# Moving weight splits and one pair of transposes in the static schedule of an eight-core attention layer

### Which function is being tuned?

```python
proj = jnp.einsum('bsd,de->bse', x, w_in)
q, k, v, g = jnp.split(proj, 4, axis=-1)
...
z = jnp.einsum('bhqd,bhkd->bhqk', qb, kb).astype(jnp.float32) * scale
log_1mb = jnp.where(past, jax.nn.log_sigmoid(-z), 0.0)
rev_cs = lax.cumsum(log_1mb, axis=log_1mb.ndim - 1, reverse=True)
log_w = jax.nn.log_sigmoid(z) + rev_cs - log_1mb
w = jnp.where(past, jnp.exp(log_w), 0.0)
...
y = jnp.einsum('bse,ed->bsd', o * jax.nn.silu(g), w_out)
return layer_norm(DEEPNORM_ALPHA * x + y, ln_g, ln_b)
```

### What does the change do?

Only the list of steps changes; no instruction is added or removed. The transposes of pair 0's second chunk go from behind value tile 6 to ahead of pair 1's scores. The splits of units 0 and 1 of duo 1's Q and gate go ahead of pair 1's second chunk, no longer behind it. The split of value tile 6 goes behind the transposes of pair 0's third chunk. Units 0 and 1 of the second value group are split right behind the first group, and units 2 and 3 one place further forward each; with the list, the order of the loads through the raw buffers changes. The split of K's second half goes ahead of K's copy for pairs 3, 4 and 7, and pair 5's K is split behind the first tile of the second value group.

```diff
--- before.py
+++ after.py
@@ -124,25 +124,24 @@
               *tile(0, 2), ("qg", 0, 2), ("qg", 0, 3), v_tile(0, 3)[0], ("turn_qg", 0, 0), ("q_read", 0, 0), *v_tile(0, 3)[1:],
               ("v_read", 0, 3), ("z", 0, 0), ("z", 0, 1), ("turn_qg", 1, 0), *v_tile(0, 4),
               ("k_read", 1, 0), ("v_read", 0, 4), ("z", 0, 2), ("k_read", 1, 1), ("q_read", 1, 0), *tile(0, 5),
-              *turn(0, 0), ("z", 1, 0), ("z", 1, 1), *qg_splits(1, 0, 1), *tile(0, 6), *turn(0, 1), ("z", 1, 2), ("qg", 1, 0), ("qg", 1, 1),
-              *turn(0, 2), *v_tile(0, 7), *qg_splits(1, 2, 3), ("v_read", 0, 7)]
-
-    steps += [("k", 2, (0, 0)), ("qg", 1, 2), ("qg", 1, 3), *values(0), ("gate", 0, 0), *qg_splits(2, 0),
+              *turn(0, 0, 1), ("z", 1, 0), *qg_splits(1, 0, 1), ("z", 1, 1), *v_tile(0, 6), *turn(0, 2), ("v_read", 0, 6),
+              ("z", 1, 2), ("qg", 1, 0), ("qg", 1, 1), *v_tile(0, 7), *qg_splits(1, 2, 3), ("v_read", 0, 7), ("split_w", 1, (V_, 0))]
+
+    steps += [("k", 2, (0, 0)), ("qg", 1, 2), ("qg", 1, 3), ("split_w", 1, (V_, 1)), *values(0), ("gate", 0, 0), *qg_splits(2, 0),
               ("k", 2, (0, 1)), ("k_read", 2, 0), *turn(1, 0), ("turn_qg", 2, 0), ("q_read", 2, 0), ("k", 2, (1, 0)),
-              *turn(1, 1, 2), *qg_splits(2, 1), k_split(3, 0), ("k", 2, (1, 1)), ("k_read", 2, 1), *values(1), ("gate", 1, 0),
-              k_split(3, 1), ("z", 2, 0)]
+              *turn(1, 1, 2), *qg_splits(2, 1), k_split(3, 0), ("k", 2, (1, 1)), k_split(3, 1), ("k_read", 2, 1), *values(1),
+              ("gate", 1, 0), ("z", 2, 0)]
 
     steps += [("z", 2, 1), ("k", 3, (0, 0)), ("z", 2, 2), ("k", 3, (0, 1)), ("k_read", 3, 0),
-              *turn(2, 0), ("turn_qg", 3, 0), ("q_read", 3, 0), ("k", 3, (1, 0)), *turn(2, 1, 2), ("split_w", 1, (V_, 0)),
-              ("qg", 2, 0), ("qg", 2, 1), k_split(4, 0), *qg_splits(2, 2), ("k", 3, (1, 1)), ("k_read", 3, 1),
-              *qg_splits(2, 3), *values(2), ("gate", 2, 0), k_split(4, 1), ("z", 3, 0)]
-
-    steps += [("qg", 2, 2), ("z", 3, 1), ("qg", 2, 3), ("z", 3, 2), ("split_w", 1, (V_, 1)), ("k", 4, (0, 0)),
+              *turn(2, 0), ("turn_qg", 3, 0), ("q_read", 3, 0), ("k", 3, (1, 0)), *turn(2, 1, 2),
+              ("qg", 2, 0), ("qg", 2, 1), k_split(4, 0), *qg_splits(2, 2, 3), ("k", 3, (1, 1)), k_split(4, 1), ("k_read", 3, 1),
+              *values(2), ("gate", 2, 0), ("z", 3, 0)]
+
+    steps += [("qg", 2, 2), ("z", 3, 1), ("qg", 2, 3), ("z", 3, 2), ("split_w", 1, (V_, 2)), ("k", 4, (0, 0)),
               ("k", 4, (0, 1)), ("k_read", 4, 0), *turn(3, 0), ("turn_qg", 4, 0), ("q_read", 4, 0), ("k", 4, (1, 0)),
-              *turn(3, 1, 2), ("split_w", 1, (V_, 2)), ("k", 4, (1, 1)), ("k_read", 4, 1), *values(3), ("gate", 3, 0),
-              ("split_w", 1, (V_, 3)), *split(5, K_), ("z", 4, 0)]
-
-    steps += [*v_tile(1, 0), ("z", 4, 1), ("z", 4, 2), ("v_read", 1, 0), *qg_splits(3, 0, 1), *tile(1, 1), *tile(1, 2),
+              *turn(3, 1, 2), ("split_w", 1, (V_, 3)), ("k", 4, (1, 1)), ("k_read", 4, 1), *values(3), ("gate", 3, 0), ("z", 4, 0)]
+
+    steps += [*v_tile(1, 0), ("z", 4, 1), ("z", 4, 2), ("v_read", 1, 0), *split(5, K_), *qg_splits(3, 0, 1), *tile(1, 1), *tile(1, 2),
               *turn(4, 0, 1), *tile(1, 3), *turn(4, 2), ("turn_qg", 5, 0), ("q_read", 5, 0), ("k", 5, (0, 0)),
               ("k", 5, (0, 1)), ("k_read", 5, 0), ("k", 5, (1, 0)), ("k", 5, (1, 1)), ("k_read", 5, 1), *split(6, K_),
               ("qg", 3, 0), ("qg", 3, 1), *qg_splits(3, 2, 3), *tile(1, 4), ("z", 5, 0), ("z", 5, 1), *tile(1, 5),
@@ -151,8 +150,8 @@
 
     steps += [("k", 6, (0, 0)), ("split_wo", 2, 0), *values(4), ("gate", 4, 0), ("split_wo", 3, 0), ("k", 6, (0, 1)),
               ("k_read", 6, 0), *turn(5, 0), ("k", 6, (1, 0)), *turn(5, 1, 2), k_split(7, 0), ("split_wo", 4, 0),
-              ("k", 6, (1, 1)),
-              ("k_read", 6, 1), *values(5), ("gate", 5, 0), k_split(7, 1), ("z", 6, 0)]
+              ("k", 6, (1, 1)), k_split(7, 1),
+              ("k_read", 6, 1), *values(5), ("gate", 5, 0), ("z", 6, 0)]
 
     steps += [("z", 6, 1), ("k", 7, (0, 0)), ("z", 6, 2), ("k", 7, (0, 1)), ("k_read", 7, 0), *turn(6, 0),
               ("turn_qg", 7, 0), ("q_read", 7, 0), ("split_wo", 5, 0), ("k", 7, (1, 0)), *turn(6, 1, 2), ("z", 7, 0),
```

### What did one profiled run look like?

How to read it: one execution, slowest core, us unless ns; L and a number is a source line. 1 busy time by engine, 2 the same in 40 slices (tenths; PEclk the granted TensorE clock), 3 DMA queues, 4 the chain that set the end, 5 groups by cost and what they waited for, 6 DMA issues and landing times.

```text
span 274.1 us, 3384 instructions; the slowest of 8 cores (271.5 to 274.1 us)
## 1 busy us (share of the span) xinstructions
PE 259.8 (95%) x1246; PEld 215.2 (79%) x1246; DVE 173.4 (63%) x261; ACT 134.8 (49%) x254; POOL 28.0 (10%) x38
## 2 busy tenths in 40 slices
PE   8899999999977999999999999999999999999990
PEld 8568888888855888887888887888888888888870
DVE  0355795138836616799598795243575556899865
ACT  2474754154632516766638761334433645677430
POOL 1440000000000003050050400000000021500200
PEclk9999999999995999999999999999999999999997
DMA  5999982600004552220244254000502222214302
GB/s 103 283 347 245 328 273 82 151 1 1 2 0 74 79 153 64 91 77 2 77 135 173 87 145 142 12 2 0 169 22 79 65 88 77 81 75 148 122 0 77
DMA packets 9087, 28.32 MB, mean 103 GB/s; under 512 B 1008, under 2 KB 1904, under 8 KB 9072
## 3 DMA queue, kind: packets, MB, share of 16 engines
q1 hardware_dynamic: 9072, 28.12, 35.1%
HBM read 27.59 MB, written 0.52 MB: 103 GB/s over the span
## 4 chain that ended last, share of the span: by engine, by line
PE 77%; DVE 9%; DMA 7%; ACT 3%; issue 2%; SPq 1%; DVEq 0%; ACTq 0%
PE ps L579 28%; PE ps L520 23%; PE ps L616 7%; PE ps L697 5%; PE ps L596 4%; PE ps L656 4%; PE ps L712 4%; DMA x_raw<-in_xT 3%; PE ps L672 3%; DMA w_raw<-in_w_v 2%; DVE w_lo L934 2%; DVE keep L978 2%; DMA w_raw<-in_w_qg 2%; ACT w_hi L753 1%; SPq L458 1%
## 5 line engine op out<-in xcount | busy, mean ns | idle before, releaser
L520 PE MATMUL ps<-x_hi,w_hi 128*128 128x512 f32 x112 | 43.7, 401 | 1.3 <-ACT x_hi L753 1.3
L579 PE MATMUL ps<-w_hi,x_hi 128*128 128x512 f32 x112 | 44.2, 394 | 0.0
L579 PE MATMUL ps<-w_hi,x_lo 128*128 128x512 f32 x112 | 43.7, 390 | 0.0
L579 PE MATMUL ps<-w_lo,x_hi 128*128 128x512 f32 x112 | 43.6, 389 | 0.0
L520 PE MATMUL ps<-x_lo,w_hi 128*128 128x512 f32 x112 | 42.6, 392 | 0.1
L520 PE MATMUL ps<-x_hi,w_lo 128*128 128x512 f32 x112 | 42.6, 390 | 0.0
L978 DVE TENSOR_TENSOR_SCAN keep<-keep,first 128x512 f32<-128x512 f32 (+1 forms) x24 | 30.9, 1290 | 11.7 <-ACT take L842 11.6
L753 ACT ACTIVATE w_hi<-w_raw 128x1024 fp32r<-128x1024 f32 (+2 forms) x30 | 26.1, 886 | 12.1 <-DMA w_raw<-in_w_v 6.9
L753 ACT ACTIVATE vv<-ps 128x512 fp32r<-128x512 f32 x16 | 9.6, 600 | 40.5 <-PE ps L579 38.6
L993 DVE TENSOR_TENSOR vv<-ps,vv 128x512 fp32r<-128x512 f32 x16 | 11.0, 691 | 25.3 <-ACT vv L753 25.1
L435 POOL TENSOR_TENSOR o_whole<-osum 128x128 f32<-128x128 f32 x7 | 4.7, 677 | 217.5 <-DVE osum L1007 217.5
(11 more groups left out here) (108 smaller groups left out, 435.3 us busy)
## 6 DMA issues: line engine op xcount, KB each, us to landing
w_raw<-in_w_qg SPq DMA_DIRECT2D x9, 512.0 KB, 5.3
x_raw<-in_xT SPq DMA_DIRECT2D x7, 512.0 KB, 7.5
w_raw<-in_w_out SPq DMA_DIRECT2D x7, 512.0 KB, 3.4
third_raw<-in_w_qg SPq DMA_DIRECT2D x5, 512.0 KB, 4.4
w_raw<-in_w_v SPq DMA_DIRECT2D x4, 512.0 KB, 7.0
w_raw<-in_w_k SPq DMA_DIRECT2D x4, 512.0 KB, 3.3
v_raw<-in_w_v SPq DMA_DIRECT2D x3, 512.0 KB, 11.6
qg_raw<-in_w_qg SPq DMA_DIRECT2D x2, 512.0 KB, 13.7
```

Of the source, the lines that this page charges most:

```text
L520: mm = nc.tensor.matmul(ps[:, bank, :], w, x, start=(k == 0 and product == 0), stop=last)
L579: mm = nc.tensor.matmul(ps[:, PROJ[kt % 2], :], x, w, start=(k == 0 and product == 0), stop=(k == KT - 1 and product == 2))
```

### How long did it take before?

| | before |
|---|---|
| median time | 277.21 us |
| time of the profiled execution | 276.15 us |
| its span, slowest core | 274.1 us |
| spans of the 8 cores | 271.5 to 274.1 us |
| TensorE busy (matmul) | 259.8 us, 95% |
| VectorE busy | 173.4 us, 63% |
| ScalarE busy | 134.8 us, 49% |
| TensorE waits in total, by line | L616 4.0, L520 1.3, L725 1.2, L672 0.2 us |

### What did the forecast say?

The prediction took TensorE to set the time; 4.0 us of waiting, 2.74 us of slow clock and 0.3 us for transposes and restart sum to 7.0 us, plus 0.1 us for earlier value splits, giving 270.1 us, range 269.2 to 272.0.

### What happened to the run time?

Change in run time: -3.0%.

The changed kernel takes 268.92 us, the median of 4 runs (268.21 to 269.15), beside 277.10 us for the kernel before, now over 4 runs as well (276.75 to 277.22). The ratio is 0.970, with a 95% interval of 0.968 to 0.972: faster by 8.2 us.

What follows compares the result with a forecast made beforehand.

Steps and rivals of the forecast that it cites:

- TensorE sets the time and what it saves comes through to the end: Whole kernel: TensorE is busy 259.8 of 274.1 us, and everything behind is released by its progress, so it moves forward too.
- the wait came from the order of the list, not from data or from too much work: At duo 1's Q and gate: data long loaded, splits late behind the second chunk's held sigmoids; the 3.98 us wait goes.
- two causes taken away: Around pair 1: transposes come ahead of value tile 6, and splits ahead of the second chunk; the 4.0 us go.
- the splits would be ready at about 79.5 us and TensorE there at about 80.1: Duo 1's units 0 and 1: from about 75.2 us, two 1.06 us copies and two 1.22 us subtractions, ready before TensorE arrives.
- 4.0 + 2.74 + 0.3 = 7.0 us for the pause and the slow clock: At duo 1's Q and gate: 4.0 us wait, 2.74 us for twelve half-clock matmuls, 0.3 us for transposes and restart.
- 0.1 us for thinning out the later stretch: Later crowded stretch: earlier value splits fall into idle time of ScalarE and VectorE, counted as 0.1 us.
- value units ahead of Q and gate in the raw buffers might hold ScalarE and stop TensorE elsewhere: Ahead of duo 2's Q and gate: TensorE could wait over 4 us and drop its clock, giving 278 us; slower 0.03.

### Why was the prediction wrong: the right mechanism, one term too small?

**Main cause of the outcome.** The kernel became 8.2 us faster mostly because TensorE no longer waits 3.98 us for the split Q and gate weights of duo 1, and no longer runs the matmuls behind that wait at half clock. With only the block around pair 1 reordered the kernel took 270.1 us beside 277.13 us, 7.0 of the 8.2 us. The rest, about 0.8 us on every core and up to 1.7 us more on some, comes from the later blocks: splits of K halves, of value units and of one Q and gate unit that VectorE and ScalarE no longer meet in the middle of crowded stretches. With those blocks alone it took 275.54 us beside 277.13 us, a difference that the times alone do not keep clear of nothing (the ratio's interval ends at 1.0003), but the stretches of all eight cores show it.

**That TensorE sets the time and what it saves comes through to the end: right.** The stretches behind the changed ones kept their lengths within 0.06 us, and on the core that was slowest before the four changed stretches sum to 8.4 of its span's 8.5 us.

**That the wait came from the order of the list, not from data or from too much work: right.** ScalarE was held at a sigmoid whose buffer came free only with transposes placed behind a value tile, and the splits stood behind that sigmoid. Moving only the splits ahead of it, or only the transposes ahead of the tile, brought the stretch from the first value tiles to pair 0's values from 68.28 to 69.44 us down to 62.5 or 62.7 us; both moves brought it to 62.2 us. The prediction spoke of two causes taken away; taking away either is enough to break the chain, and both together are worth only 0.3 to 0.5 us more.

**That the splits would be ready at about 79.5 us and TensorE there at about 80.1: right.** The second subtraction ended at 79.83 us, and TensorE started on them at 80.72 us without waiting, on a core that had begun its first value tiles 0.4 us later. One detail was read wrongly: TensorE needs only unit 0 to start, and the subtraction that ended the old wait was unit 0's (82.88 us, 1.22 us long); the one at 84.02 us was unit 1's. The sum does not hang on it.

**4.0 + 2.74 + 0.3 = 7.0 us for the pause and the slow clock: right for the core it was read from.** That core gained 7.21 us in the stretch: 6.9 us for the pause and the slow clock, by the kernel that moves only the splits, and 0.3 us from the transposes' new place, for which the sum had nothing. The other cores gained as little as 6.1 us, since the pause was the same 3.98 us on all of them and the slow clock behind it cost 1.8 to 2.9 us, the restart included. The prediction had read one core only.

**0.1 us for thinning out the later stretch: the step that failed.** It was mis-sized. The list of TensorE's waits gave only 0.2 us for that stretch, at the transposes, on the profiled core, and the prediction took 0.1 us. It measured 0.7 to 2.4 us, by core, and 1.2 us on the core that was slowest before. Four things were in it. A wait of 0.37 us ahead of duo 2's Q and gate was charged to the weight load, not to the matmul, so it was missing from the list of TensorE's waits. A like loss of 0.4 us ahead of pair 7's first scores was not in that list either. The wait at 147 us, ahead of transposes, 0.2 us on the profiled core, was 0.8 to 0.9 us on two others. And the weight load for the last unit of duo 2's Q and gate waited 0.7 us on two cores, where the load of that unit landed late, and 0.1 us on the profiled core. With the splits of K's second halves alone put back in the changed kernel, the two fixed losses returned, 0.4 us each on all eight cores. With 1.2 in place of 0.1 us the same sum gives 269.0 us, beside 268.92 us measured.

**That value units ahead of Q and gate in the raw buffers might hold ScalarE and stop TensorE elsewhere: it did not happen.** After the change no matmul of TensorE waits beyond the start. The effect was the other way round: it was before the change that a value unit held ScalarE, for 5.07 us on core 0, where TensorE then waited 0.90 us.

### What carries over to other kernels?

In a list that every engine walks in order, ask of each idle engine what stands behind the instruction that holds it. The cure may be to free the buffer or to move the work past it, and here one of the two was enough. When the bottleneck is an engine that is 95% busy, read its small gaps too, the weight loads among them and on every core: here they were worth 1.2 us of 8.4. And a wait costs more than its length if the clock falls behind it; here 3.98 us of waiting cost 5.8 to 6.9 us.

### What did the runs show of the hardware?

A pause of 3.98 us was followed by half clock on all eight cores, but not at once on each. On cores 2, 3 and 6 the twelve matmuls behind the pause stood 0.43 us apart from the second on; core 1 began so too and was back at 0.23 us from the ninth on; cores 0, 4, 5 and 7 began at 0.23 to 0.31 us, went to 0.43 us after the fourth or fifth, and stayed there to about the twelfth. The twelve took 5.1 to 5.3 us on cores 2, 3 and 6 and 4.4 us on the other five, from start to start, beside 2.75 us in the changed kernel. The timeline of core 0, before:

```profile
84.03 0.40 PE L616 MATMUL ps<-w_lo,own_hi 128*128 128x512 f32 x1
84.27 0.39 PE L616 MATMUL ps<-w_hi,own_lo 128*128 128x512 f32 x1
84.50 0.49 PE L616 MATMUL ps<-w_hi,own_hi 128*128 128x512 f32 x1
84.79 0.63 PE L616 MATMUL ps<-w_lo,own_hi 128*128 128x512 f32 x1
85.22 0.63 PE L616 MATMUL ps<-w_hi,own_lo 128*128 128x512 f32 x1
```

The Trainium skill, "TensorE: Matmul & The Clock Gate", section "Wait — 56ns, not 53.3ns?", gives 426.7 ns from start to start for 512 columns at 1.2 GHz; the trace agrees with 0.43 us. The Trainium skill, "TensorE: Matmul & The Clock Gate", section "What's actually happening", says that the number of slow matmuls differs from run to run of one kernel; here it differed from core to core of one run.

Shorter waits left the clock alone. With the transposes moved alone, one core waited 1.29 us at 142 us; the windows of that kernel that hold the wait and follow it both show a granted clock of 1.00:

```profile
138.00:142.00 4.00, 2.71 (x15) 2.10 (x14) 2.79 (x5) 3.87 (x11) 0.00 (x0) 1.00 0.41 140
142.00:146.00 4.00, 4.00 (x25) 3.49 (x24) 3.29 (x8) 2.33 (x5) 0.00 (x0) 1.00 0.26 101
```
